# The order of work around the first tile of the input projection: a filter fold, a split and three loads change places

**Profiler page.** How to read it: one execution, slowest core, us unless ns; L and a number is a source line. 1 busy time by engine, 2 the same in 40 slices (tenths; PEclk the granted TensorE clock), 3 DMA queues, 4 the chain that set the end, 5 groups by cost and what they waited for, 6 DMA issues and landing times.

```text
span 2956.0 us, 33642 instructions
## 1 busy us (share of the span) xinstructions
PE 2890.2 (98%) x14204; PEld 2374.3 (80%) x14204; DVE 1501.6 (51%) x2044; ACT 835.0 (28%) x1220; POOL 191.2 (6%) x336
## 2 busy tenths in 40 slices
PE   7899999999999999999989999999999999999997
PEld 3588888888888887788878888888888888888886
DVE  6456665985552867877664523232332223323245
ACT  4232443224443422221132222222222222222221
POOL 0001000001232011111000000000000000000000
PEclk9999999999999999999999999999999999999998
DMA  9635322333446348876535523323233222332333
GB/s 403 281 99 124 106 102 96 126 119 127 131 146 231 132 147 280 290 277 236 183 122 193 166 89 94 107 95 97 91 102 100 95 98 89 104 100 94 95 94 111
DMA packets 122744, 426.54 MB, mean 144 GB/s; under 512 B 15985, under 2 KB 16241, under 8 KB 119266
## 3 DMA queue, kind: packets, MB, share of 16 engines
q1 hardware_dynamic: 84226, 302.96, 30.7%
q0 software_dynamic: 32608, 109.89, 11.1%
q10 hardware_dynamic: 5760, 11.54, 1.1%
HBM read 396.12 MB, written 28.18 MB: 144 GB/s over the span
## 4 chain that ended last, share of the span: by engine, by line
PE 91%; DVE 4%; DMA 3%; ACT 1%; issue 1%; SPq 0%; DVEq 0%; ACTq 0%
PE ps L1787 26%; PE ps L1789 26%; PE ps L1788 26%; PE ps L1804 1%; PE ps L1757 1%; DMA hw_raw<-in_w_glu 1%; PE ps L1868 1%; PE ps L1831 1%; PE ps L1698 1%; DMA hw_raw<-in_w_in 1%; PE ps L1805 1%; DMA hw_raw<-in_w_out 1%; PE ps L1677 1%; DVE accm L1195 1%; PE ps L1758 1%
## 5 line engine op out<-in xcount | busy, mean ns | idle before, releaser
L968 DVE TENSOR_TENSOR hw_lo<-hw_raw,hw_hi 128x1024 fp32r<-128x1024 f32 (+2 forms) x512 | 583.7, 1141 | 1244.1 <-ACT hw_hi L582 1242.5
L582 ACT ACTIVATE hw_hi<-hw_raw 128x1024 fp32r<-128x1024 f32 (+2 forms) x512 | 508.1, 993 | 1563.1 <-DMA hw_raw<-in_w_fi 578.1
L1787 PE MATMUL ps<-h_hi,hw_hi 128*128 128x512 f32 x2272 | 889.2, 391 | 0.3 <-DVE hw_lo L968 0.3
L1789 PE MATMUL ps<-h_hi,hw_lo 128*128 128x512 f32 x2272 | 884.7, 389 | 0.0
L1788 PE MATMUL ps<-h_lo,hw_hi 128*128 128x512 f32 x2272 | 883.9, 389 | 0.0
L1789 PEld LDWEIGHTS ps<-h_hi,hw_lo 128*128 128x128 f32 x2272 | 426.5, 188 | 89.4
L1787 PEld LDWEIGHTS ps<-h_hi,hw_hi 128*128 128x128 f32 x2272 | 426.7, 188 | 87.7 <-issue 0.7
L1788 PEld LDWEIGHTS ps<-h_lo,hw_hi 128*128 128x128 f32 x2272 | 426.8, 188 | 87.3
L1787 PE MATMUL ps<-act_hi,hw_hi 128*128 128x512 f32 x704 | 274.0, 389 | 0.0
L1789 PE MATMUL ps<-act_hi,hw_lo 128*128 128x512 f32 x704 | 273.9, 389 | 0.0
L1788 PE MATMUL ps<-act_lo,hw_hi 128*128 128x512 f32 x704 | 273.9, 389 | 0.0
(11 more groups left out here) (312 smaller groups left out, 2869.3 us busy)
## 6 DMA issues: line engine op xcount, KB each, us to landing
hw_raw<-in_w_fi SPq DMA_DIRECT2D x176, 512.0 KB, 3.5
hw_raw<-in_w_in SPq DMA_DIRECT2D x128, 512.0 KB, 3.6
ada1m<-in_w_ar POOLq DMA_DIRECT2D x128, 512.0 KB, 5.2
ada_mix<-in_w_ac SPq DMA_DIRECT2D x16, 2048.0 KB, 15.3
hw_raw<-in_w_fo SPq DMA_DIRECT2D x64, 384.0 KB, 3.1
hw_raw<-in_w_fo SPq DMA_DIRECT2D x64, 320.0 KB, 2.8
hw_raw<-in_w_glu SPq DMA_DIRECT2D x32, 512.0 KB, 4.9
hw_raw<-in_w_out SPq DMA_DIRECT2D x32, 512.0 KB, 4.4
```

The source lines that it names most:

```text
L582: act.activation(hw_hi[slot(n)][:, 0:width(n)], hw_raw[slot(n)][:, 0:width(n)], ACT.Copy).then_inc(w_hi, 1)
L968: tt(hw_lo[s][:, 0:w], hw_raw[s][:, 0:w], hw_hi[s][:, 0:w].bitcast(F32), SUB).then_inc(w_lo, 1)
L1787: mm(out, wh(k), xh[:, k0 + k, :], start=first and k == 0, stop=False)
L1789: ins = mm(out, wl(k), xh[:, k0 + k, :], start=False, stop=last and k == nk - 1)
```

**Timings so far.**

- median of three runs: 2959.9 us
- the profiled execution: its time, its span: 2957.84 us, 2956.0 us
- TensorE (PE) busy: 2890.2 us, 98%
- VectorE (DVE), ScalarE (ACT) busy: 1501.6 us, 835.0 us
- chain that ended last, by engine: PE 91%, DVE 4%, DMA 3%, ACT 1%
- PE waits from 60 to 200 us of the span: 5.6 + 3.2 + 2.5 + 0.2 us
- first matmul of the projection (L1757): 107.35 us

**Task.**

```
shift_mix, scale_mix, ... = split(silu(c) @ w_ada + b_ada, 6)          # the same with c_ctx for the context
h_c = rms_norm(ctx, norm_mix) * (1 + cscale_mix) + cshift_mix          # (256, 2048)
h_x = rms_norm(x, norm_mix) * (1 + scale_mix) + shift_mix              # (512, 2048)
u_c = h_c @ w_in[:, :1024]
p_x = h_x @ w_in                                                       # (512, 8192)
...
kf = rfft(taps, n=2 * 512)       # the spectrum of the Hyena filter; needs no x
y  = irfft(rfft(x1 * v) * kf)
...
```

**Change tried.** In the program of the load queue, weight slot 2 and the twelfth adaLN tile are issued ahead of the wait for the eighth fold. On ScalarE, the row of adaLN tile 11 is copied after the high parts of channel tile 0 and of weight slot 0, not before them. On VectorE, the eighth fold comes ahead of the low part of weight slot 0.

```diff
@@ sync (load queue)
             sp.wait_ge(s_squ, 2 * KT)
             weights(0)
             ada_mix(11)
+            weights(2)
+            ada_mix(12)
             sp.wait_ge(kf_free, 8)
             weights(1)
-            ada_mix(12)
-            weights(2)
             ada_mix(13)
@@ scalar
-                if st:
+                if st and st < 7:
                     ada_rows(4 + st)
...
                 if st == 7:
                     h_hi_tile(0)
                     hc_hi_tile(0)
                     split_hi(0)
+                    ada_rows(4 + st)
@@ vector
                 if st == 7:
                     dve.wait_ge(s_rs, 2)
                     block(0)
+                filter_fold(st)
+                if st == 7:
                     split_lo(0)
-                filter_fold(st)
                 if st >= 2:
                     mix_coefficients(3 + st)
```

**Forecast.** The prediction took TensorE, busy for 98% of the span, as the bound, so only its gaps matter. Its terms, 4 us for the fold, 3.2 for the load and 1 for the clock, sum to about 8 us: 2952 us, range 2945 to 2958.

**After the run.** The kernel needs nearly the same time, 0.39% less.

The changed kernel took 2950.91 us in the median of 11 runs (2945.52 to 2952.42), the kernel before 2960.4 us in the median of 11 (2955.23 to 2968.96): a ratio of 0.9961, 95% interval 0.9952 to 0.9971. The kernel is faster by about 0.4%. The ratio is taken over all runs of both kernels; the two medians themselves differ by 9.5 us, and 0.39% of the median before is 11.5 us. The profiled execution took 2949.31 us, its span 2947.5 us.

The account below looks back on a forecast made before the run.

Parts of the forecast that it names:

- The fold: Ahead of tile 0 of the projection, TensorE's 5.6 us wait for the eighth fold shortens; tile 0 starts 4 us sooner.
- The load of tile 12: After tile 0, moving adaLN tile 12's load ahead of the eighth fold removes TensorE's 3.2 us wait for it.
- The clock: Around tile 0, shorter TensorE idle time may keep 2.4 GHz, returning up to half of 4.3 us; 1 us counted.
- The new limit: Ahead of tile 1: weight slot 1 still waits for the fold, splits follow; first matmul near 112 instead of 120.15 us.
- the gain is kept to the end: Behind tile 1, TensorE hardly waits and loses none of its own work, so the gain of about 8 us should last.
- The way to the other side: At tile 1: early loads delay the fold's store, slot 1 lands late behind 2 MB, no sooner start; 2962 us.

**Why the prediction was right, and where its terms were off.**

The prediction said 2952 us, within 2945 to 2958, and no more than 0.5% of gain. Measured were 2950.91 us and a ratio of 0.9961 (0.9952 to 0.9971), that is 11.5 us (8.6 to 14.2) of 2960.4; a second set of 11 runs gave 2952.24 us and 0.9971 (0.9962 to 0.998), that is 8.6 us. The sum of 8 us was made of 4 for the fold, 3.2 for a load and 1 for the clock. The waits it names are the ones that went; that the total fits so well is partly luck: the fold was counted 1.3 us and the clock's gain in tile 0 0.9 us too low, against which 1.1 us went to a longer wait for a row copy and, in one of two traces, 1.5 us to the low clock coming back.

**The main cause.** TensorE starts the second channel tile of the input projection 9.2 us sooner, counted from VectorE's first scaling of x (14.66 us behind it, against 23.90), and of this 7.0 us in one trace and 8.9 in the other are still there at the projection's fifth column block. Two waits were removed: the one for the eighth filter fold (5.6 us on TensorE, of which 0.6 remain, now for ScalarE's moved row copy) and the one for the 2 MB load of adaLN tile 12 (3.2 us). Each is worth something by itself: with only the loads reordered the kernel took 0.9977 of the time before (0.9968 to 0.9985), with only the row copy and the fold moved 0.9983 (0.9975 to 0.9992), with both 0.9961 (0.9952 to 0.9971). At the second tile they brought 3.8 and 4.4 us, and 9.2 together. They are a little more than a sum: with only the row copy and the fold moved, the wait for the load of tile 12 grows from 3.2 to 4.8 us, since tile 0 at the high clock is over 1.9 us sooner and the load is in flight for its 10 us all the same. The 9.2 us are made up of 5.3 us sooner at tile 0; 1.9 us less for tile 0 itself, at the high clock; 3.2 us of the load's wait; and 1.1 us lost to a longer wait for ScalarE's row of tile 12 (0.94 us before, 2.05 after): 5.3 + 1.9 + 3.2 - 1.1 is 9.3, within rounding of what is read.

**The fold, counted as 4 us: mis-sized.** Tile 0 came 5.3 us sooner. The prediction had 4.1 us for ScalarE's row and 1.2 for the split, and took 1.3 off, for column matmuls beside the split and for an earlier spectrum store that might land late under the new loads. No such loss was there: the fold began the moment VectorE had finished the context's low part and ended 5.55 us sooner. But that the 5.3 us agree with 4.1 and 1.2 is in part luck. TensorE's wait shrank by 5.0 us only, as the moved row copy now ends last ahead of tile 0, and the other 0.3 us come from the four column matmuls ahead of the tile, which ran at the high clock. With the row copy moved alone, tile 0 came 4.55 us sooner, and the order of fold and split brought the other 0.75.

**The load of tile 12, 3.2 us: right.** The wait of 3.2 us is gone. With all of the change except that load, put back behind the fold, TensorE waits 4.5 us for it, the second tile starts 5 us later (19.81 us behind the first scaling), and the kernel took 2954.54 instead of 2952.24 us. The wait on TensorE named the right cause here; the chain of waits, which named the small load behind it, named only the last in the queue. The Trainium skill, DMA: Bandwidth & Descriptors, section "Queues, rings and completion order", says that on each DMA engine the descriptors of a ring are consumed in order. By that rule the descriptors of a small load have those of a large one issued ahead of it on the same queue to wait for, and the trace agrees: the 512 KB issued just behind the 2 MB were 10.98 us in flight, and 3.99 us in the changed kernel, where the 2 MB had landed a microsecond before they were issued.

**The clock, counted as 1 us: mis-sized, and not the same in every run.** Tile 0 was spared its 4 us at 1.2 GHz and was 1.9 us shorter. The prediction's thought, that a shorter idle time keeps the clock up, fits: TensorE waits 0.6 us ahead of tile 0 instead of 5.6. But in one of the two traces of the changed kernel a shorter stretch at the clock 0.50 (3.2 us) came back in the next tile, behind 2.0 us of idle time, and cost 1.5 us; in the other, behind 1.8 us of idle time, it did not. The Trainium skill, TensorE: Matmul & The Clock Gate, section "Part 1: The HAM clock gate", says that the array's clock is gated to half when it has been idle. Around the first tiles the traces agree where TensorE idled for 4.5 to 5.6 us (granted clock 0.50 afterwards in all six of them). Below that the length of the idle time alone does not decide: behind 2.0 us the clock fell in one trace and behind 1.8 us in the other it did not, and behind the 3.2 and 2.6 us for which TensorE waited for tile 12's load in the two traces of the kernel before, it stayed at 1.00.

**The new limit, weight slot 1 and what stands in order behind it: right.** In the changed kernel the chain to the second tile is that load (3.99 us), its split on two engines, the preparation of the tile, the split of slot 2 and the row copy. Its position "near 112 us" of the span came out as 114.37 in one trace and 112.21 in the other. Counted from the first scaling the forecast is about 15.8 us, and 14.66 and 14.44 were measured; so it was 1.1 to 1.3 us too late, and the 112.21 is a coincidence. The first scaling itself started anywhere from 96.25 to 99.71 us in eight traces, 2.1 us apart in two of the unchanged kernel, and these differences stand there before the first moved instruction is reached: the load of weight slot 0, ahead of them all, is 17.1 to 17.2 us in front of the scaling in every trace.

**That the gain is kept to the end: right in the main.** Of the 9.2 us at the second tile, 7.0 are left at the projection's fifth column block in the first trace (1.5 of the rest went to the low clock in the second tile), and 8.9 us are there in the other. From the fifth column block on, two traces of the changed kernel took 2757.8 and 2764.9 us, two of the kernel before 2762.8 and 2765.1. The first trace alone would have suggested a further gain of 5 us, with TensorE's waits for weight splits at 1.6 us against 7.7; its repetition had 6.3 us of them.

**The way to the other side** (early loads delay the store, slot 1 lands late, 2962 us) did not happen: slot 1 took 3.99 us to land, against 3.7 us in the kernel before, and the fold waited for no store.

What stays open is the exact size between 0.3% and 0.4%. The two traces give 7 to 9 us at the fifth block, the two timed sets 8.6 and 11.5 us, and single runs of the changed kernel differ by up to 7 us. It also stays open whether weight slot 2 has to be loaded early at all: no run moved the load of tile 12 without it.

**What to carry to other kernels.**

Where an engine in a strictly ordered program does a short task that waits for somebody, look at what stands behind it: here a copy of 0.38 us, placed too early, waited for 32 small matmuls of TensorE and so held VectorE for 4.1 us, and through it TensorE. A large load that needs nothing of a semaphore should not stand behind the wait for it. When the chain of waits ends in a small load, look at what was issued just ahead on the same queue. When a change is worth a few microseconds, count positions from an instruction just ahead of the change, and take a second trace of both kernels before explaining a difference far behind it.

**What the runs showed of the hardware.**

The stretch at the low clock moves with the idle time of TensorE, and what it costs depends on how far it reaches: on one tile of the projection it cost 1.5 to 2 us, on the 32 small matmuls of an adaLN tile 1.6 us (3.49 against 1.91), and in two traces (with the row copy moved alone, and with the load of tile 12 put back) it covered both, one behind the other. Whether about 2 us of idle time bring it differs between two executions of the same kernel, and 3.2 us did not bring it at another place. The first 96 to 100 us of the span, in which the DMA engines are busy nearly all the time (a share of 0.99 over the first 96 us), vary by 3.5 us between traces, and the waits for weight splits in the rest lie between 1.6 and 7.7 us in sum (1.6 and 6.3 us in one and the same kernel). Between them these are as large as the effect of the whole change.
